# Up table read in order and multiplied by coefficient matrices, down rows alone gathered

## The diff under test

The up table is no longer gathered. It is read in order in blocks of 128 rows (512 KB) by plain DMAs, and each block is multiplied on TensorE by a dense 128x128 matrix of coefficients for a token tile: the entry for token and expert is the coefficient if the token picked the expert, and zero otherwise. Expert number a*128 + b; for each token the 128 x 128 matrix over (b, a) is a product of one-hot rows of b (made by ScalarE) and one-hot rows of a scaled by the coefficient (made by VectorE), four tokens to a group and 32 groups to a tile; the result is copied out of PSUM, by ScalarE for tile 0 and by VectorE for tile 1. Tile 0's matrix is made during the gathers of the second half of the steps, tile 1's after the last dot. The first 48 blocks are multiplied for tile 0 alone, the next 80 for both tiles, and the 48 are read a second time for tile 1.

Down rows are gathered as before, into sixteen slots. Seven picks of the sixteen in a step (four in step 1, none in step 0) go to TensorE: eight transposes of the gathered rows, a copy by ScalarE, eight matmuls with the hidden state, and VectorE takes the diagonal of the 128x128 product; in all 102 picks of 256. The queries of steps 5 to 15 run between them. The numbers of the picked experts are decoded on GpSimd from step 1 on, GELU and the softmax are done once per tile instead of once per step.

```diff
+USLOTS = 8
+ALONE = 48
...
+PE_ROWS = [(s, k) for s in range(1, STEPS) for k in ((1, 5, 9, 13) if s == 1 else (1, 3, 5, 7, 9, 11, 13))]
+PE_NO = {row: j for j, row in enumerate(PE_ROWS)}
+DVE_ROWS = [(s, k) for s in range(STEPS) for k in range(SLOTS) if (s, k) not in PE_NO]
+DVE_NO = {row: j for j, row in enumerate(DVE_ROWS)}
...
+GROUPS = P // 4
...
+def group_rows():
+
+    at = [(s, k) for s in range(NH + 1, STEPS - 2) for k in (2, 7, 12)]
+    rest = GROUPS - len(at)
+    tail = [(s, k) for s in (STEPS - 2, STEPS - 1) for k in range(SLOTS)]
+    at += [tail[i * 27 // rest] for i in range(rest)]
+    return {row: [g for g in range(GROUPS) if at[g] == row] for row in at}
...
+def up_loads():
+
+    loads = [(b, (0,)) for b in range(ALONE)]
+    again = list(range(ALONE))
+    end = ENDING + 4
+    both = P - ALONE
+    for i in range(both):
+        loads.append((ALONE + i, (0, 1)))
+        while len(again) > end and (ALONE - len(again)) * both < (i + 1) * (ALONE - end):
+            loads.append((again.pop(0), (1,)))
+    return loads + [(b, (1,)) for b in again]
+
+
+LOADS = up_loads()
...
         @block.sync
...
+            def load_up(j):
+                slot, block_no = j % USLOTS, LOADS[j][0]
+                if j >= USLOTS:
+                    sp.wait_ge(up_used, j - USLOTS + 1)
+                elif slot < 4:
+                    row_used(sp, LAST, slot)
+                else:
+                    sp.wait_ge(pd_mm, len(PE_ROWS))
+                sp.dma_start(ring_up[slot], a["expert_up"][block_no * P:(block_no + 1) * P, :]).then_inc(up_in[slot], 16)
...
         @block.gpsimd
...
+            def decode(p):
+
+                t, head, b = tile_of(p), p % NH, p % 2
+                pool.wait_ge(pos_ready, p)
+                own.link(pool.tensor_copy(index_f.rearrange("p a b -> p (a b)"), top_i[b][:, :]))
+                hot4 = hot[b].rearrange("p (h a b) -> p h a b", h=2, a=TOP)
+                own.link(pool.tensor_tensor(out=hot4, in0=hot4, in1=bc(index_f[:, 0, 0:1], [[TOP, 2], [0, TOP], [1, TOP]]), op=ALU.mult))
+                mine = picked[t][:, :, head * TOP:(head + 1) * TOP]
+                for width in (8, 4, 2):
+                    own.link(pool.tensor_tensor(out=hot4[:, :, :, 0:width], in0=hot4[:, :, :, 0:width], in1=hot4[:, :, :, width:2 * width], op=ALU.add))
+                own.link(pool.tensor_tensor(out=mine, in0=hot4[:, :, :, 0], in1=hot4[:, :, :, 1], op=ALU.add))
+                own.link(pool.tensor_scalar(out=number, in0=mine[:, 0, :], scalar1=float(NK), scalar2=None, op0=ALU.mult))
+                own.link(pool.tensor_tensor(out=number, in0=number, in1=mine[:, 1, :], op=ALU.add))
+                own.link(pool.tensor_copy(chosen[p % PICKS][:, :], number))
+                pool.engine_nop().then_inc(decoded, 1)
...
             def down(n):
                 s, k = n // SLOTS, n % SLOTS
...
+                if s == 0 and k % 8 == 0:
+                    pool.wait_ge(chosen_ready, k // 8 + 1)
+                if s > 0:
+                    row_used(pool, s - 1, k)
+                pool.indirect_dma_start(
+                    out=ring_dn[k], out_offset=None, in_=a["expert_down"],
+                    in_offset=bass.IndirectOffsetOnAxis(ap=chosen[s % PICKS][:, k:k + 1], axis=0)).then_inc(dn_in[k], 16)
...
+            for n in range(SLOTS, STEPS * SLOTS):
+                if n == SLOTS + 8:
+                    rstd_h(1)
+                if n % SLOTS == 13 and n // SLOTS < LAST:
+                    decode(n // SLOTS + 1)
...
         @block.scalar
...
+            def rows_copy(j):
+
+                act.wait_ge(rt_mm, j + 1)
+                if j >= 2:
+                    act.wait_ge(pd_mm, j - 1)
+                copy(rt[j % 2], rt_ps[:, :]).then_inc(rt_cp, 1)
...
+            def second_hot(t, g):
+
+                n = t * GROUPS + g
+                if g == 0:
+                    act.wait_ge(pick_cp, t + 1)
+                    act.wait_ge(io_ready, 1)
+                if n > 0:
+                    act.wait_ge(b_hot, n)
+                for i in range(4):
+                    own.mark(act.activation(off_sq[:, i * P:(i + 1) * P], io128, ACT.Square, bias=picked_t[t][:, 1, 4 * g + i:4 * g + i + 1]))
+                if n >= 2:
+                    act.wait_ge(c_mm, n - 1)
+                own.wait()
+                act.activation(hot_b[g % 2], off_sq, ACT.Relu, scale=-1.0, bias=1.0).then_inc(b_hot, 1)
+
...
+            def cmat_copy(g):
+
+                act.wait_ge(c_mm, g + 1)
+                copy(cmat[0][:, :, 4 * g:4 * g + 4].rearrange("p a b -> p b a"),
+                     banks[6 + g % 2].rearrange("p (b a) -> p b a", b=4)).then_inc(c_cp, 1)
...
         @block.vector
...
+                dve.wait_ge(dn_in[k], 16 * (s + 1))
+                row = ring_dn[k]
+                dve.tensor_tensor_reduce(out=row, in0=(xn_ps, x1_ps)[tile_of(s)][:, :], in1=row, scale=1.0, scalar=0.0,
+                                         op0=ALU.mult, op1=ALU.add, accum_out=dots[tile_of(s)][:, s % NH * SLOTS + k:s % NH * SLOTS + k + 1]).then_inc(dn_used, 1)
...
+            def diagonal_of(j):
+
+                s, k = PE_ROWS[j]
+                dve.wait_ge(pd_mm, j + 1)
+                at_ = s % NH * SLOTS + k
+                dve.tensor_tensor_reduce(out=ext[j % 2], in0=banks[dot_bank(j)][:, 0:P], in1=ident[:, :], scale=1.0, scalar=0.0,
+                                         op0=ALU.mult, op1=ALU.add, accum_out=dots[tile_of(s)][:, at_:at_ + 1]).then_inc(pd_used, 1)
...
+            def first_hot(t, g):
+
+                n = t * GROUPS + g
+                if g == 0:
+                    dve.wait_ge(pick_cp, t + 1)
+                if n >= 2:
+                    dve.wait_ge(c_mm, n - 1)
+                for i in range(4):
+                    at_ = 4 * g + i
+                    last = dve.tensor_scalar(out=hot_a[g % 2][:, i * P:(i + 1) * P], in0=io128, scalar1=picked_t[t][:, 0, at_:at_ + 1],
+                                             scalar2=cof_t[:, at_:at_ + 1], op0=ALU.is_equal, op1=ALU.mult)
+                last.then_inc(a_hot, 1)
+
+            def cmat_copy(g):
+
+                dve.wait_ge(c_mm, GROUPS + g + 1)
+                dve.tensor_copy(cmat[1][:, :, 4 * g:4 * g + 4].rearrange("p a b -> p b a"),
+                                banks[6 + g % 2].rearrange("p (b a) -> p b a", b=4)).then_inc(c_cp, 1)
...
         @block.tensor
...
+            def rowsT(j):
+
+                s, k = PE_ROWS[j]
+                pe.wait_ge(dn_in[k], 16 * (s + 1))
+                pe.wait_ge(rt_cp, j)
+                for c in range(KC):
+                    last = tr(rt_ps[:, c * P:(c + 1) * P], ring_dn[k][:, c * P:(c + 1) * P])
+                last.then_inc(rt_mm, 1)
...
+            def products(j):
+
+                t = tile_of(PE_ROWS[j][0])
+                pe.wait_ge(rt_cp, j + 1)
+                if j == 0:
+                    pe.wait_ge(keys_read, 2)
+                if j >= 2:
+                    pe.wait_ge(pd_used, j - 1)
+                if j in (PE_FIRST, PE_FIRST + 1):
+                    pe.wait_ge(dn_used, DVE_FIRST)
+                for c in range(KC):
+                    last = mm(banks[dot_bank(j)][:, 0:P], oTv[:, c, tok_rows[t]], rt[j % 2][:, c * P:(c + 1) * P], c == 0, c == KC - 1)
+                last.then_inc(pd_mm, 1)
...
+            def cmat_group(t, g):
+
+                n = t * GROUPS + g
+                pe.wait_ge(a_hot, n + 1)
+                pe.wait_ge(b_hot, n + 1)
+                if g == 0:
+                    pe.wait_ge(pick_cp, t + 1)
+                if g == 1:
+                    pe.wait_ge(coft_cp, t + 1)
+                if n >= 2:
+                    pe.wait_ge(c_cp, n - 1)
+                for i in range(4):
+                    last = mm(banks[6 + g % 2][:, i * P:(i + 1) * P], hot_b[g % 2][:, i * P:(i + 1) * P], hot_a[g % 2][:, i * P:(i + 1) * P])
+                last.then_inc(c_mm, 1)
+
...
+            def dense_part(j, t, half):
+                block_no, slot = LOADS[j][0], j % USLOTS
+                return mm(banks[dense_bank(t, half)][:, :], cmat[t][:, block_no, :], ring_up[slot][:, cols[half]],
+                          j == first_load[t], j == last_load[t])
+
+            def dense(j):
+                pe.wait_ge(up_in[j % USLOTS], 16 * (j // USLOTS + 1))
+                if j == first_load[0]:
+                    pe.wait_ge(c_cp, GROUPS)
+                    pe.wait_ge(rt_cp, len(PE_ROWS))
+                if j == first_load[1]:
+                    pe.wait_ge(c_cp, 2 * GROUPS)
+                    pe.wait_ge(pd_used, len(PE_ROWS))
+                for t in LOADS[j][1]:
+                    for half in range(2):
+                        last = dense_part(j, t, half)
+                    if t == 0 and j == last_load[0]:
+                        last.then_inc(y_done, 1)
...
+            for j, (s, k) in enumerate(PE_ROWS):
+                rowsT(j)
+                if j > 0:
+                    products(j - 1)
```

(308 more changed lines are left out.)

336 lines of the change are left out of this document (88 added, 248 removed).

## What the kernel has to compute

```python
q = (x @ w_query).reshape(B, T, H, 2, 128)
s1 = einsum('bthd,nd->bthn', q[..., 0, :], sub_keys_1)      # 128 keys each
s2 = einsum('bthd,nd->bthn', q[..., 1, :], sub_keys_2)
v1, i1 = top_k(s1, 16); v2, i2 = top_k(s2, 16)
cand_s = v1[..., :, None] + v2[..., None, :]                # 256 sums
cand_e = i1[..., :, None] * 128 + i2[..., None, :]
top_s, top_pos = top_k(cand_s, 16)
experts = take_along_axis(cand_e, top_pos)                  # (256 tokens, 8 heads, 16)
g = softmax(top_s)
hdn = gelu(einsum('chkd,cd->chk', expert_down[experts], x)) # 32768 dots of 1024
y = einsum('chk,chkd->cd', g * hdn, expert_up[experts])
```

## The kernel as it stood

| what | number |
|---|---|
| time, median of 3 runs | 908.92 us (908.45 to 909.4) |
| the profiled execution's own time | 911.14 us |
| its span | 909.2 us |
| granted TensorE clock, mean | 0.99 of full speed |
| busy: TensorE matmul, VectorE, ScalarE, GpSimd | 86%, 59%, 18%, 58% of the span |
| the DMA queue of the gathers | 268.48 MB, 74.4% of 16 engines' span |
| DMA rate from 400 to 441 us, and from 860 to 880 us | 409 and 410 GB/s |
| chain that ended last | DMA 33%, TensorE 30%, GpSimd 22%, issue 9%, VectorE 5% |

### One profiled run, no edit

The page is one execution under the profiler, slowest core; times in us unless marked ns, Lnnn a source line. Parts: engine busy times, 40 slices in busy tenths (PEclk is TensorE's granted clock), DMA queues, the critical chain, the costliest instruction groups (busy, mean ns, idle before and its releaser), DMA issues.

```text
span 909.2 us, 8487 instructions
## 1 busy us (share of the span) xinstructions
PE 780.4 (86%) x2420; PEld 384.9 (42%) x2420; DVE 538.5 (59%) x1450; ACT 161.6 (18%) x511; POOL 524.2 (58%) x638
## 2 busy tenths in 40 slices
PE   6999999999989887888988787878788787777785
PEld 3886555555545343333424242433334242222232
DVE  2231455423999776666666666667666666665434
ACT  1121133211121210203020202202020202021010
POOL 7700000000767777777777777776677767777760
PEclk9999899999989999999999999999999999999999
DMA  9944254045899999999999999999999999999993
GB/s 252 253 129 186 93 197 174 1 158 212 324 402 403 375 410 410 409 409 409 409 409 409 409 410 410 409 409 410 409 410 410 409 411 410 409 409 410 409 410 149
DMA packets 108100, 307.90 MB, mean 339 GB/s; under 512 B 28704, under 2 KB 31520, under 8 KB 108064
## 3 DMA queue, kind: packets, MB, share of 16 engines
q0 software_dynamic: 73792, 268.48, 74.4%
q1 hardware_dynamic: 29136, 38.87, 13.0%
q10 hardware_dynamic: 5136, 0.15, 0.4%
HBM read 305.88 MB, written 1.05 MB: 338 GB/s over the span
## 4 chain that ended last, share of the span: by engine, by line
DMA 33%; PE 30%; POOL 22%; issue 9%; DVE 5%; ACT 0%; POOLq 0%; DVEq 0%; ACTq 0%
PE bank L1284 24%; DMA region_w<-in_expert_up,chosen 22%; POOL region_w L532 17%; DMA gates<-in_expert_down,chosen 6%; PE xn_ps L1284 3%; POOL gates L532 3%; DMA gates<-in_expert_up,chosen 2%; PE bank L1289 2%; POOL dn_spare L532 1%; DVE region_w L1178 1%; POOL pool_bd L532 1%; DMA region_q<-in_w_in 1%; DMA g1c<-in_norm_g 1%; DVE gates L1178 1%; DMA pool_bd<-in_expert_down,chosen 1%
## 5 line engine op out<-in xcount | busy, mean ns | idle before, releaser
L1284 PE MATMUL bank<-region_w,pool_bd 128*128 128x512 f32 x972 | 468.6, 610 | 106.1 <-DMA region_w<-in_expert_up,chosen 102.6
L1284 PEld LDWEIGHTS bank<-region_w,pool_bd 128*128 128x128 f32 x972 | 169.7, 190 | 377.3 <-issue 303.4
L532 POOL DMA_INDIRECT region_w<-in_expert_up,chosen x250 | 236.8, 947 | 88.6 <-issue 55.4
L1178 DVE CUSTOM_DVE_ANT_0 region_w<-xn_ps,region_w 128x1024 f32<-128x1024 f32 x128 | 156.4, 1223 | 106.4 <-DMA region_w<-in_expert_down,chosen 106.4
L532 POOL DMA_INDIRECT region_w<-in_expert_down,chosen x128 | 120.8, 944 | 39.0 <-issue 36.0
L1178 DVE CUSTOM_DVE_ANT_0 gates<-xn_ps,gates 128x1024 f32<-128x1024 f32 x64 | 78.1, 1222 | 40.8 <-DMA gates<-in_expert_down,chosen 38.4
L520 POOL TENSOR_TENSOR stat<-stat 128x1 f32<-128x1 f32 x2 | 0.4, 202 | 174.9 <-ACT gates L696 174.9
L745 ACT ACTIVATE pool_bd<-ident,pool_bd 128x128 f32<-128x128 f32 x250 | 79.6, 390 | 90.6 <-PE bank L1284 67.8
L1284 PE MATMUL bank<-region_q,xT 128*128 128x512 f32 (+3 forms) x224 | 86.5, 520 | 0.0
L532 POOL DMA_INDIRECT gates<-in_expert_down,chosen x64 | 60.6, 948 | 25.0 <-issue 18.3
L597 ACT ACTIVATE pool_bd<-bank 128x256 f32<-128x256 f32 (+2 forms) x46 | 17.5, 383 | 273.9 <-PE bank L1284 249.9
(11 more groups left out here) (250 smaller groups left out, 687.7 us busy)
## 6 DMA issues: line engine op xcount, KB each, us to landing
region_q<-in_w_in SPq DMA_DIRECT2D x5, 2048.0 KB, 8.1
region_q<-in_w_query SPq DMA_DIRECT2D x1, 6144.0 KB, 22.7
region_w<-in_w_out SPq DMA_DIRECT2D x1, 4096.0 KB, 22.7
region_w<-in_expert_up,chosen POOLq DMA_INDIRECT x250, 15.2
region_q<-in_w_in SPq DMA_DIRECT2D x16, 128.0 KB, 3.2
region_w<-in_wb_nsa SPq DMA_DIRECT2D x1, 2048.0 KB, 13.7
region_w<-in_wb_mla SPq DMA_DIRECT2D x1, 2048.0 KB, 12.7
region_q<-in_w_query SPq DMA_DIRECT2D x1, 2048.0 KB, 8.1
```

The lines of the kernel that those rows point to most:

```text
L532: pool.indirect_dma_start(out=row, out_offset=None, in_=table, in_offset=bass.IndirectOffsetOnAxis(ap=chosen[s % PICKS][:, k:k + 1], axis= ...
L1178: dve.tensor_tensor_reduce(out=row, in0=xn_ps[:, :], in1=row, scale=1.0, scalar=0.0, op0=ALU.mult, op1=ALU.add, accum_out=hdn[s % 2][:, k: ...
L1284: return pe.matmul(out_, lhsT, rhs, start=start, stop=stop)
```

## A guess before measuring

The old kernel was taken as transfer-bound, the new one as bound by GpSimd and ScalarE to the last dot (661 us), ScalarE's groups to 732, TensorE's matmuls to 914, then 7 us: 921. Forecast 920 us, between 890 and 947.

## On the chip

Run time went up by 26.7%.

The changed kernel takes 1150.06 us (median of 8 runs, 1147.36 to 1155.42), the kernel before 907.89 us in the same series; the ratio is 1.267, 95% interval 1.265 to 1.270. The profiled execution took 1150.84 us, its span is 1149.1 us.

What follows compares the result with a forecast made beforehand.

Steps and rivals of the forecast that it cites:

- 416 matmuls of 512 columns at 0.4375 us, 182 us: Last stage, after tile 1's coefficient matrix: TensorE's matmuls take 182 us, above the transfers' 154, and end at 914.
- Tile 1's coefficient matrix: 66 us, set by ScalarE's groups: After the last dot: 5 us for GELU and transposes, then 32 groups on ScalarE at 2.05 us, 66 us, ending at 732.
- The gathers and decodes: Down-row stage: sixteen gathers 19.9 us plus a 5.5 us decode on GpSimd, 25.4 us a step; last dot near 661.
- 18 had been reckoned for ScalarE: Last two steps before the last dot: ScalarE needs about 63 us where GpSimd needs 45.
- The way to the other side, a short decode: Down-row stage: decode 3 us, ScalarE keeping up, about 23 us a step, end near 878 us; chance of faster 0.29.
- the forecast's own steps: Whole kernel: last dot near 661, tile 1's coefficient matrix at 732, matmuls done at 914, 7 us end, 921.
- the gain of the transfers: Where the change acts: 176 plain loads replace 256 of 512 gathers; the bytes alone would save about 100 us.

Runs made afterwards that it cites:

- the bfloat16 run: The changed kernel with its dense matmuls reading the upper 16 bits of coefficients and up rows as bfloat16, loads as before: 914.84 us, 1.009 times the kernel before.

## Looking back

### Why the direction was right and the size wrong

The measured outcome is 1150 us against a forecast of 920, outside its range of 890 to 947. The main cause: after the last dot the kernel has 512 float32 matmuls of 512 columns to do in sequence, each costs TensorE 0.858 us, and nothing is left to hide them under. With the columns halved and all else as it was, a matmul cost 0.43 us and the kernel took 936.95 us instead of 1150.06; with the bytes of the loads halved it took 1147.94; with seven eighths of the dots on TensorE left out, 1142.57.

- **The step that failed: 416 matmuls of 512 columns at 0.4375 us, 182 us.** They took 356 us (785 to 1141 us of the span, TensorE busy in all of it). That TensorE would set this stage was right; the price of a matmul was half of the true one. It was divided wrongly: a row of the kernel before, x20 in 8.75 us, was read as twenty matmuls, but the trace writes two records for one float32 matmul of the program, so the row was ten matmuls at 0.875. The page before had the warning: the expert stage calls 497 matmuls (512 less the 15 left to VectorE), and its largest row alone counts x972. The Trainium skill, in "FP8 and Floating Point Precision", section "TensorE Precision Notes", has a true float32 matmul take four passes through the array; an estimate from that, if a pass takes one clock a column, is 4 x 512 columns at 2.4 GHz, 0.853 us, and the trace agrees with 0.858 at a granted clock of 1.00. At half the columns, where a matmul cost what the forecast had for it, the kernel took 936.95 us, inside the forecast's range and slower than before, as forecast. In bfloat16 the trace has one record for each matmul, and the kernel took 914.84 us.
- **Tile 1's coefficient matrix: 66 us, set by ScalarE's groups.** It took 111 us, for the same reason: under it TensorE has 96 dense matmuls and 32 groups of four small ones, 82.4 + 28.5 us, and it was TensorE that ended last, with ScalarE busy 62 us of 111. At half the columns this stretch took 73 us and at bfloat16 about 69, near the forecast.
- **The gathers and decodes: near the forecast.** GpSimd issues a gather every 1.24 us, a decode took 4.6 us where 5.5 was estimated, and a step 24.5 where 25.4 was forecast; the last dot was there at 671 us instead of 661. That it fell only 10 us off is in part luck: the last gather was issued at 635 us, 8 earlier than forecast (598 + 45 = 643), and the dots lagged 36 us behind it, where 18 had been reckoned for ScalarE (63 less 45, though its items, 14 x 1.1 and 17 x 2.7, add up to 61). ScalarE's matrix copies took 1.05 us instead of 0.6, 8 us more for 17. With seven eighths of the dots on TensorE left out, the lag was 29 us and ScalarE was busy 57.8 of the 62 us from 600 to 662, but TensorE's clock was lower there; how the 36 us divide between the two engines stays open.
- **The way to the other side, a short decode, did not matter.** The decode was shorter than forecast by 0.9 us a step, and the stage behind it lost 220 us more than forecast.
- **What the sum would have been.** With 0.858 us a matmul and 0.89 a group put in, the forecast's own steps give 661 + 5 + 111 + 357 + 7 = 1141 us, within 1% of the measured 1150.
- **Where the gain of the transfers went.** Before, TensorE did about the same matmuls (468.6 us busy) under the gathers, which it waited for; the last up row landed at 897.7 us. After, the last down row is done with at 671 us, 227 us earlier, and then 478 us follow (671 to 1149) where 11.5 followed before: 478 - 227 - 11.5 = 240 us more. Reading less bought time only on the engine that had been waiting, and the matmuls that had run beside the gathers now stood behind them.

### What to carry to other kernels

Before a matmul is priced from a trace, count the calls in the program that made the row and divide by those, not by the records. When a change shortens the transfers that other work was hidden under, add up that work alone, in its new place: here 512 matmuls at 0.858 us are 439 us that must run after the last dot, more than the 227 us that could be won. In bfloat16, where the loads bound again, the same structure came out 0.9% slower than the old kernel, whose matmuls were still float32.

### What the runs showed that was not expected

- A copy of 128x512 out of PSUM that writes every 128th number of its target took 1.05 us on ScalarE and 1.03 to 1.05 on VectorE; a 128x512 copy on ScalarE to runs of 128 numbers had taken 0.594 in the kernel before. No run changed the target alone.
- With seven eighths of the TensorE dots left out, the granted clock stood at 0.50 from 400 to 440 us, the 1.2 GHz level, with TensorE busy 16.1 of those 40 us; it was 1.00 from 700 to 740 us, once the dense matmuls kept TensorE busy throughout. GpSimd set the pace in those 40 us (busy 31.2, and 29.8 in the kernel after), so nothing was lost there that shows.
- Plain loads of 512 KB took 9.1 us from issue to landing in the bfloat16 run, where the DMA moved 409 GB/s, and 3.5 us in the last stage of the kernel after, where it moved 182: the stage with the longer landing time moved the blocks faster.
